# A hybrid diffusion trunk on one core: squares of the RMS norms added up on VectorE during the preceding stage, and two products with the matrix of ones instead of eight

## The edit

Norm 0 stays as it is. In norms 1 to 8 ScalarE takes the squares of tiles 0 to 6 inside the loop of the preceding stage, each one step after its tile of `x` was added; only the square of tile 7 is left in `norm`. The square of tile 0 goes into `rstd`, and VectorE adds those of tiles 1 to 6 to it, one after each `add_x`. TensorE then multiplies the matrix of ones with that sum and with the square of tile 7. Its wait ahead of the norm asks for three results fewer, and where the mixer is the attention the odd norm's sum lies in another PSUM slot. The rounding of weights, `add_x`, the root, the reciprocal and all that follows them are the same.

```diff
         def norm_slot(k):
 
-            return 0 if k else 3
+            if k == 0:
+                return 3
+            return 2 if k % 2 and KINDS[k // 2] == 2 else 0
+
+        SUMS = KT - 2
...
             def norm(k, n_used):
 
-                if n_used:
-                    pe.wait_ge(job_used, n_used)
+                ps = result[norm_slot(k)]
+                if k == 0:
...
+                    return
+                pe.wait_ge(job_used, max(n_used - (SLOTS - 1), 0))
                 if k == 1:
                     pe.wait_ge(mod_ready, START_BATCHES)
-                for kt in range(KT):
-                    pe.wait_ge(sq_done, KT * k + kt + 1)
-                    for c0, c1 in HALVES:
-                        mm = nc.tensor.matmul(result[norm_slot(k)][:, c0:c1], ones_d[:], sq[kt % 2][:, c0:c1],
-                                              start=(kt == 0), stop=(kt == KT - 1))
-                    mm.then_inc(sq_used, 1)
+                pe.wait_ge(sums_done, SUMS * k)
+                for c0, c1 in HALVES:
+                    nc.tensor.matmul(ps[:, c0:c1], ones_d[:], rstd[:, c0:c1], start=True, stop=False, skip_group_check=True)
+                pe.wait_ge(sq_done, KT * (k + 1))
+                for c0, c1 in HALVES:
+                    mm = nc.tensor.matmul(ps[:, c0:c1], ones_d[:], sq[(KT - 1) % 2][:, c0:c1], start=False, stop=True,
+                                          skip_group_check=True)
+                mm.then_inc(sq_used, 1)
...
+            def square(k, kt):
+
+
+                updated, before = x_updates(k)
+                if kt == 0:
+                    act.wait_ge(h_full, KT * k)
+                    if split_norms[k]:
+                        act.wait_ge(h_ready, KT * split_norms[k])
+                    nc.scalar.activation(warm[:, k:k + 1], ones_d[:, 0:1], ACT.Sqrt)
+                act.wait_ge(updated, before + kt + 1)
+                if kt >= 3:
+                    act.wait_ge(sums_done, SUMS * (k - 1) + kt - 2)
+                dst = rstd if kt == 0 else sq[kt % 2]
+                nc.scalar.activation(dst[:], x[:, kt, :], ACT.Square).then_inc(sq_done, 1)
+
             def norm(k, plain):
-                for kt in range(KT):
-                    if k:
-                        updated, before = x_updates(k)
-                        if kt == 0:
-                            act.wait_ge(h_full, KT * k)
-                            if split_norms[k]:
-                                act.wait_ge(h_ready, KT * split_norms[k])
-
-                            nc.scalar.activation(warm[:, k:k + 1], ones_d[:, 0:1], ACT.Sqrt)
-                        act.wait_ge(updated, before + kt + 1)
-                    if KT * k + kt >= 2:
-                        act.wait_ge(sq_used, KT * k + kt - 1)
-                    nc.scalar.activation(sq[kt % 2][:], x[:, kt, :], ACT.Square).then_inc(sq_done, 1)
-                act.wait_ge(sq_used, KT * (k + 1))
+                if k == 0:
...
+                else:
+                    square(k, KT - 1)
+                act.wait_ge(sq_used, KT + k)
...
+                        if o:
+                            square(2 * layer + 1, o - 1)
...
+                    elif p0 == LAST_DOWN and index:
+                        square(2 * layer + 2, index - 1)
...
+            def sum_square(k, kt):
+
+
+                if not 0 < kt < KT - 1:
+                    return
+                dve.wait_ge(sq_done, KT * k + kt + 1)
+                if kt > 1:
+                    dve.wait_ge(sums_done, SUMS * (k - 1) + kt - 1)
+                V.tensor_tensor(rstd[:], rstd[:], sq[kt % 2][:], ALU.add).then_inc(sums_done, 1)
+
...
                     for o in range(KT):
                         project(n_out + KT + o, o, o % SLOTS, layer)
+                        sum_square(2 * layer + 1, o)
...
                     add_x(index, result[n % SLOTS], mod[:, layer % 2, :], 2 * (40 + index)).then_inc(job_used, 1)
+                    if p0 == LAST_DOWN:
+                        sum_square(2 * layer + 2, index)
             norm(2 * DEPTH, True)
```

More of the change, by code:

```diff
@@ L46 @@
 FRESH = {p: max(p0 for what, p0, _ in SEGMENTS if what == "up" and p0 <= p and p0 != 20) for p in range(NPAIR)}
+LAST_DOWN = SEGMENTS[-1][1]
 LAST = [p0 + n - 1 for what, p0, n in SEGMENTS if what == "up" and p0 != 18]
@@ L285, in trunk @@
         dve_step, act_step = sem("dve_step"), sem("act_step")
-        sq_done, sq_used = sem("sq_done"), sem("sq_used")
+        sq_done, sums_done, sq_used = sem("sq_done"), sem("sums_done"), sem("sq_used")
         sqrt_done, rstd_done = sem("sqrt_done"), sem("rstd_done")
@@ L529, in norm @@
             def norm(k, n_used):
-                if n_used:
-                    pe.wait_ge(job_used, n_used)
+                ps = result[norm_slot(k)]
+                if k == 0:
+                    for kt in range(KT):
+                        pe.wait_ge(sq_done, kt + 1)
+                        for c0, c1 in HALVES:
+                            mm = nc.tensor.matmul(ps[:, c0:c1], ones_d[:], sq[kt % 2][:, c0:c1],
+                                                  start=(kt == 0), stop=(kt == KT - 1))
+                        mm.then_inc(sq_used, 1)
+                    return
+                pe.wait_ge(job_used, max(n_used - (SLOTS - 1), 0))
                 if k == 1:
                     pe.wait_ge(mod_ready, START_BATCHES)
-                for kt in range(KT):
-                    pe.wait_ge(sq_done, KT * k + kt + 1)
-                    for c0, c1 in HALVES:
-                        mm = nc.tensor.matmul(result[norm_slot(k)][:, c0:c1], ones_d[:], sq[kt % 2][:, c0:c1],
-                                              start=(kt == 0), stop=(kt == KT - 1))
-                    mm.then_inc(sq_used, 1)
+                pe.wait_ge(sums_done, SUMS * k)
+                for c0, c1 in HALVES:
+                    nc.tensor.matmul(ps[:, c0:c1], ones_d[:], rstd[:, c0:c1], start=True, stop=False, skip_group_check=True)
+                pe.wait_ge(sq_done, KT * (k + 1))
+                for c0, c1 in HALVES:
+                    mm = nc.tensor.matmul(ps[:, c0:c1], ones_d[:], sq[(KT - 1) % 2][:, c0:c1], start=False, stop=True,
+                                          skip_group_check=True)
+                mm.then_inc(sq_used, 1)
             def tokens(dst, src, tiles):
@@ L909, in mixer_constants @@
                     act.dma_start(box[:], box_kept).then_inc(mixer_landed, 16)
-            def norm(k, plain):
-                for kt in range(KT):
-                    if k:
-                        updated, before = x_updates(k)
-                        if kt == 0:
-                            act.wait_ge(h_full, KT * k)
-                            if split_norms[k]:
-                                act.wait_ge(h_ready, KT * split_norms[k])
-                            nc.scalar.activation(warm[:, k:k + 1], ones_d[:, 0:1], ACT.Sqrt)
-                        act.wait_ge(updated, before + kt + 1)
-                    if KT * k + kt >= 2:
-                        act.wait_ge(sq_used, KT * k + kt - 1)
-                    nc.scalar.activation(sq[kt % 2][:], x[:, kt, :], ACT.Square).then_inc(sq_done, 1)
-                act.wait_ge(sq_used, KT * (k + 1))
+            def square(k, kt):
[10 more added lines that the diff above has]
+                nc.scalar.activation(dst[:], x[:, kt, :], ACT.Square).then_inc(sq_done, 1)
+            def norm(k, plain):
+                if k == 0:
+                    for kt in range(KT):
+                        if kt >= 2:
+                            act.wait_ge(sq_used, kt - 1)
+                        nc.scalar.activation(sq[kt % 2][:], x[:, kt, :], ACT.Square).then_inc(sq_done, 1)
+                else:
+                    square(k, KT - 1)
+                act.wait_ge(sq_used, KT + k)
                 if k % 2 == 0 and k < 2 * DEPTH:
```

## The program it belongs to

```python
def rms_norm(x, g):
    xf = x.astype(F32)
    y = xf * lax.rsqrt(jnp.mean(xf * xf, axis=-1, keepdims=True) + EPS)
    return (y * g.astype(F32)).astype(x.dtype)

def trunk_layer(x, cond, i, p, rows, cols, cache):
    sh1, sc1, gt1, sh2, sc2, gt2 = modulation(cond, p['ada_w'][i], p['ada_b'][i], x.dtype)
    h = rms_norm(x, p['norm1'][i]) * (1 + sc1) + sh1
    ...                                   # the mixer of layer i: pooling, HGRN2, differential attention, pooling
    x = x + gt1 * y.astype(x.dtype)
    h = rms_norm(x, p['norm2'][i]) * (1 + sc2) + sh2
    f = conv_ffn(h, rows, cols, p['ffn_w_up'][i], p['ffn_conv_w'][i], p['ffn_conv_b'][i], p['ffn_w_down'][i])
    x = x + gt2 * f.astype(x.dtype)
    return x, produced
```

## Baseline

| | before |
|---|---|
| time, median of 3 runs | 3382.32 us |
| time, lowest and highest | 3380.1 and 3383.89 us |
| span of the profiled execution | 3382.6 us |
| busy share of the span: TensorE, VectorE, ScalarE, GpSimd | 92%, 61%, 30%, 25% |
| mean granted TensorE clock, share of full speed | 0.967 |
| share of the chain that ended last: all TensorE, the norms' products (line 538) | 81%, 2.5% |

### Profiler output for the unedited kernel

One profiled execution on the slowest core, in us unless ns is written; L12 is line 12 of the kernel. 1 busy time (PEld: TensorE's weight loads), 2 busy tenths in 40 slices (PEclk: granted clock), 3 DMA queues, 4 the chain that ended last, 5 costly groups with the idle time before them and its releaser, 6 DMA issues.

```text
span 3382.6 us, 53338 instructions
## 1 busy us (share of the span) xinstructions
PE 3119.9 (92%) x22456; PEld 2954.7 (87%) x22456; DVE 2063.0 (61%) x3822; ACT 1028.1 (30%) x1655; POOL 855.5 (25%) x404
## 2 busy tenths in 40 slices
PE   5899999979999989999989888889999996999998
PEld 3699998979999979999988777779999995999997
DVE  5377374547677748648635666747737543884863
ACT  2333232232323233223223334433323223332322
POOL 0123323322221222332332111122322330333332
PEclk8899999989999999999999899999999998999999
DMA  8233334311111233333331111123333331222221
GB/s 347 98 138 128 135 138 150 101 58 54 57 55 49 80 103 131 135 128 125 113 102 52 41 37 41 51 90 136 126 138 129 115 110 77 66 75 75 82 94 69
DMA packets 98158, 340.82 MB, mean 101 GB/s; under 512 B 11520, under 2 KB 19968, under 8 KB 97152
## 3 DMA queue, kind: packets, MB, share of 16 engines
q1 hardware_dynamic: 87408, 316.07, 27.1%
q10 hardware_dynamic: 10512, 21.34, 1.7%
HBM read 327.40 MB, written 9.96 MB: 100 GB/s over the span
## 4 chain that ended last, share of the span: by engine, by line
PE 81%; DVE 14%; ACT 2%; issue 2%; DMA 1%; SPq 0%; ACTq 0%; DVEq 0%
PE acc L448 52%; PE acc L465 6%; PE acc L724 4%; PE acc L491 3%; PE acc L432 3%; PE acc L480 3%; PE acc L538 2%; PE acc L652 2%; DVE ffn_acc_v L1675 2%; PE acc L544 1%; DVE ffn_acc_a L1675 1%; DVE ffn_sq L1238 1%; DVE hgrn_qs L1447 1%; DVE h_lo L1252 1%; DVE ffn_rstd L1226 1%
## 5 line engine op out<-in xcount | busy, mean ns | idle before, releaser
L424 POOL TENSOR_TENSOR w_lo<-w_raw,w_hi 128x1024 fp32r<-128x1024 f32 (+2 forms) x400 | 855.3, 2144 | 2490.3 <-ACT w_hi L887 2490.3
L448 PE MATMUL acc<-h_hi,w_hi 128*128 128x320 f32 x2816 | 663.1, 317 | 39.4 <-DVE h_lo L1252 39.2
L448 PE MATMUL acc<-h_lo,w_hi 128*128 128x320 f32 x2816 | 646.4, 311 | 0.0
L448 PE MATMUL acc<-h_hi,w_lo 128*128 128x320 f32 x2816 | 646.4, 311 | 0.0
L1675 DVE SCALAR_TENSOR_TENSOR ffn_acc_v<-acc,ffn_conv,ffn_acc_v 128x441 f32<-128x441 f32 (+3 forms) x880 | 543.9, 618 | 92.0 <-ACT ffn_acc_v L1178 92.0
L1675 DVE SCALAR_TENSOR_TENSOR ffn_acc_a<-acc,ffn_conv,ffn_acc_a 128x441 f32<-128x441 f32 (+3 forms) x880 | 544.8, 619 | 52.3 <-ACT ffn_acc_a L1178 42.4
L887 ACT ACTIVATE w_hi<-w_raw 128x1024 fp32r<-128x1024 f32 (+2 forms) x400 | 372.4, 935 | 582.9 <-DMA w_raw<-in_wall 250.9
L448 PEld LDWEIGHTS acc<-h_hi,w_hi 128*128 128x128 f32 x2816 | 468.7, 189 | 71.5 <-issue 52.9
L448 PEld LDWEIGHTS acc<-h_lo,w_hi 128*128 128x128 f32 x2816 | 475.3, 189 | 0.0
L448 PEld LDWEIGHTS acc<-h_hi,w_lo 128*128 128x128 f32 x2816 | 475.2, 189 | 0.0
L448 PE MATMUL acc<-g_hi,w_hi 128*128 128x320 f32 x1408 | 329.6, 316 | 25.4 <-DVE ffn_acc_a L1675 25.1
(11 more groups left out here) (228 smaller groups left out, 4122.9 us busy)
## 6 DMA issues: line engine op xcount, KB each, us to landing
w_raw<-in_wall SPq DMA_DIRECT2D x552, 512.0 KB, 3.5
w_start<-in_wall SPq DMA_DIRECT2D x40, 512.0 KB, 10.6
box_kept<-box ACTq DMA_DIRECT2D x1, 5120.0 KB, 17.1
box<-box_kept ACTq DMA_DIRECT2D x1, 5120.0 KB, 16.9
x<-in_x SPq DMA_DIRECT2D x1, 2560.0 KB, 11.2
out_y<-pool_h SPq DMA_DIRECT2D x8, 320.0 KB, 2.4
pool_w<-in_pool_w ACTq DMA_DIRECT2D x2, 1024.0 KB, 4.7
pool_inv<-in_inv ACTq DMA_DIRECT2D x1, 1280.0 KB, 6.2
```

The costliest lines, as they stand in the source:

```text
L424: nc.gpsimd.tensor_tensor(w_lo[t % RAW][:, at], w_raw[t % RAW][:, at], w_hi[n % SLOTS][:, at].bitcast(F32), ALU.subtract).then_inc(lo_done, 1)
L448: mm = nc.tensor.matmul(result[j][:, c0:c1], w[:, wk], h[:, c0:c1], start=(k == 0 and u == 0), stop=(k == nk - 1 and u == 2), skip_group_c ...
```

## Expected

TensorE's work on weights bounds the stages, with a serial stretch at each norm. Norms 2 to 8 save 49 us and norm 1 about 9, together 58, less a few for a lower clock: 3326 us, range 3316 to 3340.

## On the chip

New time over old: 0.9833, so faster.

The changed kernel takes 3325.72 us (median, 3322.2 to 3327.29) against 3381.21 us for the kernel before beside it (3379.32 to 3383.89): 55.5 us less, ratio 0.9833 with a 95% interval of 0.9821 to 0.9845. The span of the profiled execution is 3325.2 us, 57.4 us less than before. The shares of busy time hardly moved (TensorE 92%, VectorE 64%, ScalarE 31%, GpSimd 26%), and the granted clock is 0.967 as before.

What follows compares the result with a forecast made beforehand.

Steps and rivals of the forecast that it cites:

- The saving of 7.0 us in a later norm: Stretch behind tile 7's addition: 9.13 us of products, less one square (0.74) and one product (1.4), saves 7.0 us.
- The sum over the norms: All changed norms: norms 2 to 8 give 7 x 7.0 = 49 us, norm 1 about 9 us, together 58 us.
- the extra square and addition fit into the idle time: Last products of a stage: VectorE and ScalarE idle about 2.5 us per product, so the stage should not get longer.
- The cost of an addition of squares, estimated at 0.8 us,: On VectorE inside the stage: one more addition of 640 elements takes 0.8 us, estimated from the square.
- The product with the sum, which was said to cost nothing: At the stage's end on TensorE: this product runs while VectorE adds tile 7, so it costs nothing.
- The few microseconds set aside for a lower clock: At the norms: a few us off the 58 us gain, for a product at a lower clock after its wait.
- The way to a slower kernel: Inside stages: late squares delay rounding or VectorE in 56 steps; at 1.3 us each, about 3397 us; slower 0.02.

## Afterwards

### Why the prediction was right, and where its terms were off

**The main cause.** The kernel gains 55.5 us (3381.21 to 3325.72) because behind each of eight stages TensorE makes one product after tile 7's square where it had made eight, and it takes both halves of the change for that. Squares added up early, but with eight products again, the kernel took 3368.77 us, 12 us better than before. Two products, but with the squares and additions behind the stage, it took 3381.57 us, as before. The single products stood on the path with about 1 us each; dropping them pays if the sum that replaces them is ready when the stage ends. The changed kernel also lets TensorE begin the norm before tile 7 is added; no run takes that out alone, so its share is open.

**The saving of 7.0 us in a later norm** (9.13 us of products less a square of 0.74 and a product of 1.4) was right: from the addition of tile 7 to the reciprocal, norms 4, 5, 6 and 8 got 7.0 us shorter, norms 2 and 3 7.3 us. The product that is left took 1.36 us in the chain.

**The sum over the norms** (9 + 7 x 7.0 = 58 us) was right in total, 58.01 us, by luck: its misses cancel. Norm 1 gave 9.75 us, mainly because its last product took 1.54 us and not 2, and norms 2 and 3 gave 0.3 us more each. Norm 7 gave 5.63 us: in the kernel before, TensorE had already begun that norm's products while tile 7 was still to be added (2857.26 against 2857.47 us), so less of its stretch was left to take out.

**That the extra square and addition fit into the idle time** of about 2.5 us per product was right for TensorE: its products of the stage end when they did, and its weight loads wait 1.0 us in all for GpSimd's splits, against 0.8 us before. It was not right for the end of VectorE's share, as the next term shows.

**The cost of an addition of squares, estimated at 0.8 us,** was right only while GpSimd rests: the addition of tile 6's square took 0.83 us in norm 8. In norms 2 to 6 GpSimd splits weights at that time, and it took 1.79 us. It then ends 0.8 us after the stage's last product, and tile 7's addition to x, behind it in VectorE's order, starts 0.73 us after that product. In a kernel that leaves the additions of squares out it starts 0.04 us after it, and from that product to the reciprocal norms 2 to 6 are 3.4 us shorter in all. The sum of the prediction holds no such wait: 58.0 less 3.4 is 54.6 us, beside the 55.5 us that were measured, though the 95% interval of the measured gain, 52.4 to 60.5 us, would fit 58 us too. The product with the sum, which was said to cost nothing, waits for the same addition (4.7 us in five norms); it costs nothing more, since tile 7's addition and square take longer.

**The few microseconds set aside for a lower clock** were not needed: the granted clock is 1.00 over the changed kernel's two products in each of norms 2 to 8. Only in norm 1 it is 0.82 over the last product, which took 1.54 us in the place of about 1.35. That the forecast of 3326 us lies within 1 us of the measured time is luck in this too: about 2 us kept back for the clock cover part of the 3.4 us of VectorE's wait. The danger was real, though: with the additions moved behind the stage TensorE waited 6.57 us in norm 4, the granted clock fell to 0.56 (mostly 1.2 GHz instead of 2.4), and the two products took 4.24 us in the place of 2.66.

**The way to a slower kernel** (56 late squares that delay the rounding or VectorE by 1.3 us each) did not come about: VectorE waits for squares, 64.1 us in all, but TensorE's stage in norm 4 is as long as it was, and what reaches the path is the 0.7 us at the end of five stages.

### What to carry to other kernels

A reduction that sits between two stages is worth splitting: what needs only the tiles that are done can be added up during the stage on engines with idle time, and only the last tile's share is left for the gap. Fewer products alone bring nothing if the work that replaces them lands in the same gap; ask what must be done after the last tile has come, and price only that. Look at who else runs while the moved work runs: here the cheap addition doubled beside GpSimd and cost 0.7 us in five of eight norms.

### What the runs showed of the hardware that was not expected

In the changed kernel an addition on VectorE with both inputs in SBUF does not get done beside GpSimd's subtraction on SBUF; it finishes after it. Of the 48 additions of squares 33 overlap a subtraction, and each of them ends 0.68 to 0.69 us after it; the other 15 take 0.82 to 0.83 us. One pair from norm 2 of the changed kernel, in the timeline:

```profile
668.22 2.40 POOL L429 TENSOR_TENSOR w_lo<-w_raw,w_hi 128x1024 fp32r<-128x1024 f32 x1 [1.11 <-ACT w_hi L902]
...
669.51 1.79 DVE L1286 TENSOR_TENSOR ffn_rstd<-ffn_rstd,ffn_sq 128x640 f32<-128x640 f32 x1 [0.81 <-ACT ffn_sq L939]
```

and one from norm 8, where no weights are left to split:

```profile
3305.99 0.83 DVE L1286 TENSOR_TENSOR ffn_rstd<-ffn_rstd,ffn_sq 128x640 f32<-128x640 f32 x1 [0.81 <-ACT ffn_sq L939]
```

GpSimd ends at 670.62 and the addition at 671.30, 0.68 us later, whether it had begun 1.1 us before GpSimd's end, as here, or 1.8 us before it, as two tiles earlier in norm 2, where it is recorded with 2.47 us (661.80 to 664.27, GpSimd 661.18 to 663.59). The addition to x, with one input in PSUM, takes its 1.01 us also with GpSimd at the same work throughout (119.92 to 120.93, GpSimd from 119.07 to 121.43).

The Trainium skill, page "SBUF — State Buffer", section "SBUF: two separate sides", says that a VectorE operation with two SBUF inputs and a GpSimd operation that reads SBUF take one pair of ports as an exclusive lock, the first to start holding it for its whole instruction. The trace agrees with that rule in all these rows. In all 33 pairs GpSimd had started first, so they do not show whether VectorE holds up GpSimd in turn.
